# Wider filler products in the routing step, a dense tail split by output halves, and another order in the normalisations

### Which function is being tuned?

```python
def rms_norm(x, g):
    y = x * lax.rsqrt(jnp.mean(x * x, axis=-1, keepdims=True) + EPS)
    return y * g

def moe_swiglu(h, w_router, w_gate, w_up, w_down):
    logits = jnp.einsum('bsd,de->bse', h, w_router)
    top_val, top_idx = lax.top_k(logits, TOP_K)
    gates = jax.nn.softmax(top_val, axis=-1)
    combine = jnp.sum(jax.nn.one_hot(top_idx, N_EXPERTS) * gates[..., None], axis=-2)
    out = jnp.zeros_like(h)
    for e in range(N_EXPERTS):
        out = out + combine[..., e:e + 1] * swiglu(h, w_gate[e], w_up[e], w_down[e])
    return out

for l in range(2):
    h = rms_norm(x, attn_pre_g[l])
    ...                       # latent attention on six heads, pooling on four groups
    x = x + rms_norm(mix, attn_post_g[l])
    h = rms_norm(x, ffn_pre_g[l])
    f = swiglu(h, w_gate_d[0], w_up_d[0], w_down_d[0]) if l == 0 else moe_swiglu(h, ...)
    x = x + rms_norm(f, ffn_post_g[l])
```

### Which lines change?

In the routing the filler products are 256 columns wide rather than 128 (the right operand is x rather than the identity), their counts are 5, 2 and 6 rather than 8, 2 and 8, and three more stand behind the rank products. In the dense mixer's last unit the down product of tile 0 is split by output halves, with the turn of tile 1's activations between them. In every junction the mean is made differently: VectorE adds eps to the first half's sum ahead of its products, and ScalarE's root takes the second half's sum as input and the first as bias. In the last normalisation VectorE weighs each bank ahead of ScalarE's square of it, and its operations on the two tiles are interleaved. Ahead of the last down product the sums so far go into the banks before the last activations are turned, not after.

```diff
--- before.py
+++ after.py
@@ -946,7 +946,8 @@
                     square(jb(layer, f"{name}{t}{n}")[:, :], D, dst, (layer, name, t, n), n * BK)
                 act.wait_ge(mean_ready, (2 * layer + (name == "f")) * TT + t + 1)
                 root_no[layer, name, t] = len(root_no) + 1
-                activation(root["f", t], sq["f", t], ACT.Sqrt, bias=eps[:, :]).then_inc(roots, 1)
+                act.wait_ge(squares, square_no[layer, name, t, 1])
+                activation(root["f", t], sq_half[t], ACT.Sqrt, bias=sq["f", t]).then_inc(roots, 1)
 
             def round_piece(layer, i):
 
@@ -1280,10 +1281,12 @@
             roots_ahead()
             for t in range(TT):
                 for n, dst in enumerate((sq["f", t], sq_half[t])):
-                    act.wait_ge(spread, LAST_GROUP * 4 + 2 * t + n + 1)
+                    act.wait_ge(h_ready, 8 * TT + 2 * t + n + 1)
                     square(B_LAST[t][n][:, :], D, dst, (DEPTH, "f", t, n), n * BK)
                 act.wait_ge(mean_ready, 3 * TT + t + 1)
-                root_of(DEPTH, "f", t)
+                act.wait_ge(squares, square_no[DEPTH, "f", t, 1])
+                root_no[DEPTH, "f", t] = len(root_no) + 1
+                activation(root["f", t], sq_half[t], ACT.Sqrt, bias=sq["f", t]).then_inc(roots, 1)
 
 
         @block.vector
@@ -1316,9 +1319,10 @@
                     a = n * BK
 
                     dve.wait_ge(squares, square_no[layer, name, t, n])
+                    if n == 0:
+                        V_.tensor_tensor(sq["f", t], sq["f", t], eps, ALU.add).then_inc(mean_ready, 1)
                     drain(V_.tensor_tensor(h[:, t, a:a + BK], jb(layer, f"{name}{t}{n}")[:, :], gpost[:, a:a + BK],
                                            ALU.mult), layer, f"{name}{t}{n}")
-                V_.tensor_tensor(sq["f", t], sq["f", t], sq_half[t], ALU.add).then_inc(mean_ready, 1)
                 link(inverse(layer, "f", t, name))
                 wait_drained(dve, layer, f"{name}{t}0", f"{name}{t}1")
                 dve.wait_ge(gpre_loaded, 16 * (number + 1))
@@ -1373,6 +1377,8 @@
                         low_half(j, 1)
 
             def attention(layer):
+                if layer == 0:
+                    dve.wait_ge(pad_ready, 1)
                 before = (0, "f") if layer else 0
                 rounded = 2 * TT * layer
                 if layer == 0:
@@ -1862,18 +1868,34 @@
             with dve.Else():
                 dve.nop()
             dve.wait_ge(gpost_last, 16)
-            for t in range(TT):
-                for n in range(2):
-                    half = slice(n * BK, (n + 1) * BK)
-                    dve.wait_ge(squares, square_no[DEPTH, "f", t, n])
-                    V_.tensor_tensor(facc[:, t, half], B_LAST[t][n][:, :], gpost[:, half], ALU.mult).then_inc(h_ready, 1)
-                V_.tensor_tensor(sq["f", t], sq["f", t], sq_half[t], ALU.add).then_inc(mean_ready, 1)
-                link(inverse(DEPTH, "f", t))
-                dve.wait_ge(h_ready, 8 * TT + 2 * t + 2)
-                for n in range(2):
-                    half = slice(n * BK, (n + 1) * BK)
-                    V_.scalar_tensor_tensor(x[:, t, half], facc[:, t, half], rs["f", t], x[:, t, half], ALU.mult, ALU.add)\
-                        .then_inc(x_updated, 1)
+
+            def weighed(t, n):
+                half = slice(n * BK, (n + 1) * BK)
+                dve.wait_ge(spread, LAST_GROUP * 4 + 2 * t + n + 1)
+                V_.tensor_tensor(facc[:, t, half], B_LAST[t][n][:, :], gpost[:, half], ALU.mult).then_inc(h_ready, 1)
+
+            def first_mean(t):
+                dve.wait_ge(squares, square_no[DEPTH, "f", t, 0])
+                V_.tensor_tensor(sq["f", t], sq["f", t], eps, ALU.add).then_inc(mean_ready, 1)
+
+            def new_x(t, n):
+                half = slice(n * BK, (n + 1) * BK)
+                V_.scalar_tensor_tensor(x[:, t, half], facc[:, t, half], rs["f", t], x[:, t, half], ALU.mult, ALU.add)\
+                    .then_inc(x_updated, 1)
+
+            weighed(0, 0)
+            weighed(0, 1)
+            first_mean(0)
+            weighed(1, 0)
+            link(inverse(DEPTH, "f", 0))
+            weighed(1, 1)
+            dve.wait_ge(h_ready, 8 * TT + 2 * TT)
+            first_mean(1)
+            for n in range(2):
+                new_x(0, n)
+            link(inverse(DEPTH, "f", 1))
+            for n in range(2):
+                new_x(1, n)
 
 
         @block.tensor
@@ -2133,14 +2155,15 @@
                     last = nc.tensor.transpose(bank[2 + s][:, k * P:(k + 1) * P], acts[:, s, k * P:(k + 1) * P], ident[:, :])
                 last.then_inc(tr_full, 1)
 
-            def down(s_w, s_a, b0, start, stop):
-
-                for n in range(2):
+            def down(s_w, s_a, b0, start, stop, halves=(0, 1)):
+
+                for n in halves:
                     for k in range(KF):
                         last = split_mm(bank[b0 + n][:, :], aT_hi[:, s_a, k, :], aT_lo[:, s_a, k, :],
                                         part_d(hi, s_w, k, n), part_d(lo, s_w, k, n),
                                         start and k == 0, stop and k == KF - 1)
-                last.then_inc(d_used, 1)
+                if 1 in halves:
+                    last.then_inc(d_used, 1)
 
             FIRST_K, SECOND_K = range(0, KD // 2), range(KD // 2, KD)
 
@@ -2149,8 +2172,7 @@
                 for b in range(4):
                     pe.wait_ge(bank_free[b], USES_BEFORE_UNITS[0][b] - (b in (2, 3)))
 
-                def unit(c, t, s, first=False, start=False, stop=False):
-
+                def unit(c, t, s, first=False, start=False, stop=False, at_end=False):
 
                     u = c * 2 + t
                     pe.wait_ge(gu_split, c * 2 + 1)
@@ -2173,7 +2195,11 @@
                             down(1 - s, 1, 6, start, stop)
                         else:
                             pe.wait_ge(d_split, c + 1)
-                            down(s, 0, 4, start, stop)
+                            down(s, 0, 4, start, stop, (0,) if at_end else (0, 1))
+                            if at_end:
+                                pe.wait_ge(gated, DU)
+                                turn(1)
+                                down(s, 0, 4, start, stop, (1,))
 
                 unit(0, 0, 0, first=True)
                 transposes(0, "fT", 1, TT)
@@ -2189,9 +2215,7 @@
                         for t in range(TT):
                             unit(j * 2 + s, t, s)
                 unit(DCH - 1, 0, 0)
-                unit(DCH - 1, 1, 0, stop=True)
-                pe.wait_ge(gated, DU)
-                turn(1)
+                unit(DCH - 1, 1, 0, stop=True, at_end=True)
                 pe.wait_ge(aT_ready, DU)
                 down(0, 1, 6, False, True)
 
@@ -2199,14 +2223,14 @@
 
                 wait_drained(pe, 1, "o00")
                 for i in range(n):
-                    mm(jb(1, "o00")[:, 0:P], ident[:, :], ident[:, :], start=True, stop=True)
+                    mm(jb(1, "o00")[:, 0:2 * P], ident[:, :], x[:, 0, 0:2 * P], start=True, stop=True)
 
             def route():
                 pe.wait_ge(rank_tables_loaded, 48)
                 wait_free(1, "logits")
                 for t in range(TT):
                     if t:
-                        keep_busy(8)
+                        keep_busy(5)
                         transposes(1, "fT", t, 3 * TT)
                         keep_busy(2)
                     wait_drained(pe, 1, f"fT{t}0", f"fT{t}1")
@@ -2215,7 +2239,7 @@
                                   wr[:, k, :], start=(k == 0), stop=(k == KD - 1))
                 fill(last, 1, "logits")
 
-                keep_busy(8)
+                keep_busy(6)
                 pe.wait_ge(chosen_ready, 1)
                 wait_free(1, "ranks")
                 o = jb(1, "ranks")
@@ -2225,6 +2249,7 @@
                 mm(o[:, 2 * EXPERTS:3 * EXPERTS], ones[:, :], chosen[:, 0, :], start=True, stop=False)
                 last = mm(o[:, 2 * EXPERTS:3 * EXPERTS], ones[:, :], chosen[:, 1, :], start=False, stop=True)
                 fill(last, 1, "ranks")
+                keep_busy(3)
 
                 for b in range(8):
                     pe.wait_ge(bank_free[b], USES_BEFORE_UNITS[1][b])
@@ -2443,9 +2468,9 @@
 
             def last_of(x):
                 alone = not isinstance(x, int)
-                turn_acts(x, 1)
                 if not alone:
                     facc_to_banks(False)
+                turn_acts(x, 1)
                 sum_down(x, 1)
                 if alone:
                     for t in range(TT):
```

### Where does the old version spend its time?

How to read it: one execution, slowest core, us unless ns; L and a number is a source line. 1 busy time by engine, 2 the same in 40 slices (tenths; PEclk the granted TensorE clock), 3 DMA queues, 4 the chain that set the end, 5 groups by cost and what they waited for, 6 DMA issues and landing times. The chain is left out here.

```text
span 1227.8 us, 17257 instructions
## 1 busy us (share of the span) xinstructions
PE 1193.8 (97%) x7166; PEld 629.5 (51%) x7166; DVE 320.3 (26%) x559; ACT 261.5 (21%) x444; POOL 21.3 (2%) x48
## 2 busy tenths in 40 slices
PE   9999999998999999999999999999999999999986
PEld 6977888886988344334334333334433323333332
DVE  6786454546684210001011001101000000000102
ACT  6565444335562101000100001010000001001101
POOL 3000000001200000000000000000000000000000
PEclk9999999998989999999999999999999999999999
DMA  9429545624657999999999999999999999999994
GB/s 332 170 69 329 192 170 199 239 76 137 216 206 304 374 391 400 420 412 421 422 424 419 414 420 422 425 419 425 417 415 422 420 423 419 424 418 414 422 424 189
DMA packets 94540, 419.07 MB, mean 341 GB/s; under 512 B 11936, under 2 KB 39344, under 8 KB 71936
## 3 DMA queue, kind: packets, MB, share of 16 engines
q1 hardware_dynamic: 92288, 412.51, 83.8%
q0 software_dynamic: 1888, 5.41, 1.4%
q10 hardware_dynamic: 288, 0.07, 0.0%
HBM read 416.92 MB, written 1.05 MB: 340 GB/s over the span
## 5 line engine op out<-in xcount | busy, mean ns | idle before, releaser
L2339 PE MATMUL bank<-ring,xT 128*64 128x384 f32 (+1 forms) x2048 | 400.3, 543 | 0.0
L2339 PEld LDWEIGHTS bank<-ring,xT 128*64 128x64 f32 x2048 | 142.1, 137 | 249.5 <-issue 247.8
L2373 PE MATMUL bank<-ring,aT_main 128*64 128x512 f32 x896 | 197.9, 594 | 3.6 <-DMA ring<-in_w_down_e 3.6
L2373 PEld LDWEIGHTS bank<-ring,aT_main 128*64 128x64 f32 x896 | 62.6, 137 | 129.2 <-issue 122.9
L2332 PE MATMUL bank<-ring,xT 128*32 128x384 f32 (+1 forms) x1024 | 105.7, 545 | 2.8 <-DMA ring<-in_w_gate_e 2.5
L1885 PE MATMUL bank<-hi,eT_hi 128*128 128x512 f32 x176 | 70.4, 400 | 1.7 <-DVE eT_lo L1552 1.7
L1889 PE MATMUL bank<-hi,eT_lo 128*128 128x512 f32 x176 | 68.8, 391 | 0.0
L1888 PE MATMUL bank<-lo,eT_hi 128*128 128x512 f32 x176 | 68.7, 390 | 0.0
L2332 PEld LDWEIGHTS bank<-ring,xT 128*32 128x32 f32 x1024 | 28.9, 109 | 67.4 <-issue 60.5
L1523 DVE TENSOR_TENSOR lo<-raw_pair,hi 128x2048 fp32r<-128x2048 f32 x22 | 50.2, 2291 | 24.8 <-ACT hi L1113 24.8
L2363 PE MATMUL bank<-ring,aT_extra 128*32 128x256 f32 x896 | 51.7, 381 | 0.0
(11 more groups left out here) (264 smaller groups left out, 1290.9 us busy)
## 6 DMA issues: line engine op xcount, KB each, us to landing
ring<-in_w_down_e SPq DMA_DIRECT2D x40, 2048.0 KB, 26.4
ring<-in_w_gate_e SPq DMA_DIRECT2D x64, 1024.0 KB, 21.9
ring<-in_w_up_e SPq DMA_DIRECT2D x64, 1024.0 KB, 21.9
ring<-in_w_gate_e SPq DMA_DIRECT2D x64, 768.0 KB, 23.0
ring<-in_w_up_e SPq DMA_DIRECT2D x64, 768.0 KB, 26.3
ring<-in_w_down_e SPq DMA_DIRECT2D x32, 1024.0 KB, 21.2
raw_pair<-in_w_gate_d SPq DMA_DIRECT2D x11, 1024.0 KB, 5.3
raw_pair<-in_w_up_d SPq DMA_DIRECT2D x11, 1024.0 KB, 7.9
```

The costliest lines, as they stand in the source:

```text
L2339: last = mm(main[s][j * MAIN:(j + 1) * MAIN, 0:w], xt[:, k, 0:MAIN], piece[:, (2 * j + s) * w:(2 * j + s + 1) * w], start=(k == 0), stop=( ...
L2373: last = mm(D_MAIN[j * MAIN:(j + 1) * MAIN, :], aT_main[:, a:a + MAIN], piece[:, (k % 2) * D + j * BK:(k % 2) * D + (j + 1) * BK], start=( ...
```

### How fast was the old version?

| | before |
|---|---|
| median of 3 runs | 1229.73 us (1225.54 to 1234.19) |
| profiled execution | 1229.98 us, span 1227.8 us |
| mean granted TensorE clock | 0.985 |
| TensorE matmuls busy | 1193.8 us (97%) |
| VectorE busy | 320.3 us (26%) |
| ScalarE busy | 261.5 us (21%) |
| HBM read | 416.92 MB, 340 GB/s over the span |

### What was expected?

The prediction took the weight stream to bound the expert stage. Its terms, -2.5 us plus 0.4 us expected for the routing clock, summed to about -2 us, or 1227.6 us; it predicted 1227.5 us, between 1223.0 and 1231.5.

### Faster or slower?

Run time went down by 0.52%.

The changed kernel takes 1222.0 us (median of 10 runs, 1220.31 to 1224.25) against 1229.3 us of the kernel before (10 runs, 1224.21 to 1235.58). The ratio is 0.9948, 95% interval 0.9929 to 0.9966, so 0.52% or about 6.4 us faster.

The account below looks back on a forecast made before the run.

Parts of the forecast that it names:

- The weight stream sets the time: Expert stage: the weight stream is the bound, DMA share 1.01, with about 3.2 us of stream lost around the routing.
- the gather that gets faster: Routing, behind the rank products: the gather lies behind the weight stream, so its speeding up brings little; no size given.
- the rank products come sooner: Routing: if the clock holds, wide fillers hide and the ranks take about 1.1 us, cutting the stream gap by 1.1 us.
- One chance in two that the clock holds: Routing: even odds of the full clock, since the logits still run with few columns ahead of them.
- six wide fillers delay the ranks by 2 us: Routing with the clock lost: the fillers take about 5 us from 392.7 and delay the ranks by 2 us.
- Junctions and dense tail: Reciprocal's wait and short add leave the junctions' path, -1.3 us over three exposed places; TensorE's wait in dense tail goes, -0.2 us.
- The last normalisation: Kernel's very end: the twice-standing wait goes and a 0.7 us product replaces a 0.8 us square as first step, -0.8 us.
- the sums ahead of the last turn: Accumulated sums run ahead of the last turn: removes a wait of about a microsecond but bares the copies, -0.2 us.
- The parts without the clock: Dense tail -0.2, junctions -1.3, last normalisation -0.8 and sums ahead of the last turn -0.2 us: together -2.5 us.
- the clock's two outcomes: Routing: held, -1.1 us of stream gap; lost, ranks delayed by 2 us; one chance in two, expected about +0.4 us.

### Why was the prediction wrong?

The prediction was 1227.5 us, from 1223.0 to 1231.5, a gain of about 2 us; the median is 1222.0 us, below the range, with a gain of about 6.4 us (ratio 0.9948).

**The main cause of the gain is that TensorE's clock stays at 2.4 GHz through the routing, because the new fillers cover more of TensorE's time there.** With these fillers alone in the kernel before, the kernel gained 0.24% (0.04% to 0.44%), 2.9 us. With the old fillers back in the changed kernel it took 1226.62 us; measured beside it, the same kernel with fillers of the new width and number, on the identity, took 1222.86 us, 3.8 us less. The stretch from tile 1's logits to the first expert product is 11.63 us with them, at a granted clock of 1.00, and 15.11 us in the kernel before, where the clock falls to 0.50 behind tile 1's logits. The Trainium skill, page "TensorE: Matmul & The Clock Gate", Part 1, says that "activity releases the throttle". The traces agree: the stretch stays at 1.00 with more filling. The same Part says that how many matmuls run at the low clock at a kernel's start differs from run to run. The traces show such a difference in the middle of the kernel: four microseconds of layer 1's attention are at 0.50 in one execution and at 1.00 in another of the same code.

Point by point:

- *"The weight stream sets the time; the gather that gets faster lies behind the stream, so it brings little."* This step failed, and it put the gather, the eight products of 512 columns that bring the tokens into the experts' order, at nothing. It took the DMA share of 1.01 as the bound. But the first down load is issued 10.77 or 10.78 us behind the first expert product before and after the change, while its distance from the restart of the stream goes from 15.32 to 13.05 us. The loads' queue waits for places in the ring of weight buffers that TensorE has yet to read, 224 us of the 304 us from 396 to 700 us, while TensorE waits 5.6 us for weights in the whole expert stage. From the first expert product to the last scatter it is 809.66 us in the changed kernel and 810.65 us in the kernel before (809.7 to 811.5 in eight kernels profiled), so the stage does not grow by what is saved ahead of it. So the gather's 2.4 us (6.00 to 3.60) count in full: 6.4 us sooner at the first expert product are 7.05 us sooner at the last down load (1176.10 and 1169.05 us).
- *With the clock held, the rank products come sooner: -1.1 us.* Right as far as it goes. From tile 1's logits to the gather it is 1.06 us less (7.95 to 6.89 us), and VectorE's wait for the ranks goes from 2.25 to 1.04 us, against 1.1 forecast. What is missing is the 2.42 us from the gather to the first expert product (7.16 to 4.74 us), the term of the step above. Both together are the 3.48 us of the stretch.
- *One chance in two that the clock holds; lost, six wide fillers delay the ranks by 2 us.* It held in all four profiles taken with the full new amount of filling, one execution each: the changed kernel, the fillers alone, the same on the identity, and twice as many narrow ones. The delay was never put to the test. The chance was put too low: the logits' few columns were weighed, but not the fillers in front of them, which grow from 0.61 to 1.03 us, nor the wait of 0.43 us that they close; which of these counts was not separated.
- *The parts added up as if each stood alone.* They do not. With the old fillers in the changed kernel the clock falls in tile 1's logits, which take 2.71 us in place of 1.92, and the stretch is 16.75 us, longer than in the kernel before. So in the traces the fillers are worth 5.1 us of the stretch in the new order and 3.5 in the old; in the medians it is 3.8 and 2.8 us, too near to each other to tell apart. That sooner fall was seen in both profiles with the old amount of filling in the new order; what in the new order brings it was not isolated.
- *Junctions and dense tail, about 0.45 us at each of three exposed places and 0.2 us for the tail.* Right where it can be read, at two of the three. Between tile 0's and tile 1's logits it is 6.69 us with the old junction (382.18 to 388.87 us in the kernel with the fillers alone) and 6.27 us with the new one (381.16 to 387.43 us in the kernel without them): 0.42 us, and 0.43 us between the kernel before (6.69) and the changed one (6.26). Dense tail and junction together: 11.12 to 10.53 us, 0.59 against 0.65 forecast. The third, behind layer 0's attention, stays open: VectorE's last dense activations come at 281.53 us before and at 281.30 us after, but at 281.25 us with the fillers alone, whose junctions are the old ones.
- *The last normalisation, 0.8 us, and the sums ahead of the last turn, 0.2 us.* Right: 0.90 us (11.14 to 10.24 us from the last scatter to the end), and 0.33 us (5.04 to 4.71 us from the last expert activations to the last down product).

The parts without the clock were put at 2.5 us; four of the five places show 2.25 us (0.59, 0.43, 0.90, 0.33), and the fifth cannot be read. The forecast weighed the clock's two outcomes to a loss of 0.4 us. With the clock held it came to a gain of 3.6 us, and with the gather's 2.4 us it would have come to 6.0, near the 6.4 measured. About 1.3 us of the 8.3 us between the two profiled spans are the attention's clock in these two executions.

### What carries over to other kernels?

A DMA share of one does not show that the stream is the bound: look at what the loads' queue waits for and at which event the later issues keep a fixed distance from. Where small matmuls and waits on VectorE stand in a row, the clock they leave to the large matmuls behind them is worth more than their own time; fill the stretch with as many columns as fit into the waits, and read the granted clock itself, because a busy share of 4.00 of 4.00 us stood beside 0.50 (old fillers in the new order, 3.01 busy in the four microseconds before) as well as beside 1.00 (changed kernel, 3.80 before). After each change in the order of such a stretch read its clock again: with the old fillers the new order had the clock fall at about 388.3 us in place of 393, and the stretch grew from 15.11 to 16.75 us.

### What did the runs show of the hardware?

- The granted clock did not follow the contents of the fillers: products of the identity with itself held it as well as products with x.
- 32 narrow products did what 16 of twice the width did, and took hardly longer: the third group, 12 products of 128 columns (x24 in the timeline, each being two instructions), 2.92 us, and 6 of 256 columns 2.84 us.
- The clock fell without a long pause of TensorE. With the old fillers in the new order it fell at about 388.3 us, and from 381.16 us on TensorE had waited only 0.56 and 0.43 us, between logits of 8 columns and fillers and transposes of 128. Without the fillers behind the ranks it fell in the gather, behind a wait of 1.10 us.
- A clock that fell in layer 1's attention went with 2.9 us more: the same part of the code took 27.68 us where the clock was low from about 356 to 362 us, and 24.75 us where it was at 1.00. No fillers stand there.
- The kernel before varied more from execution to execution than the changed one: 1224.21 to 1235.58 us in the 10 runs beside it and 1223.73 to 1233.19 us in 31 others, against 1220.31 to 1224.25 us in 10. The mean granted clock of those 31 went from 0.985 to 0.996, that of the changed kernel's 10 from 0.991 to 0.995. That the clock of the routing falls in some executions of the kernel before and not in others would explain it; only one execution of it was looked at in detail, so that part is argued and not shown.
